# A second block whose position tables are loaded in the feed-forward stage, with a reordered latent key chain

### What does this kernel compute?

```python
for l in range(DEPTH):                                   # 2 layers
    x = x + 0.5 * swiglu_2(rms_norm_2(x, ffn1_norm[l]), ffn1_w1[l], ffn1_w3[l], ffn1_w2[l])
    h = rms_norm_2(x, mix_norm[l])
    z = h @ w_in[l]                                      # 1024 x 6752
    ...
    qa, ka = rms_norm_2(na_q ...), rms_norm_2(na_k ...)  # 8 heads of 64
    y_na = neighborhood_attention(qa, ka, va, na_rpb[l]) # scores + position bias, column window masked
    g_f = log_sigmoid(gfl @ gla_gf_up[l] + gla_gf_bias[l]) / GLA_GATE_TAU   # rank 16; g_b alike
    y_gla = rms_norm_2(gla_bidirectional(gq, gk, gv, g_f, g_b), ...) * silu(gr)
    # latent attention, 4 heads of 128 + 64
    q = rms_norm_2(rms_norm_2(c_q) @ w_uq); kv = rms_norm_2(c_kv) @ w_ukv
    k = rms_norm_2(concat(k_nope, k_rope));  q, k = rope of their last 64 columns
    y_mla = blocked_softmax_attention(q, k, v, MLA_QK_HEAD ** -0.5)
    mixed = sum(sigmoid(gates[i]) * (y_i @ w_br_i[l]))   # three branches
    x = x + mixed @ w_out[l]
    x = x + 0.5 * swiglu_2(rms_norm_2(x, ffn2_norm[l]), ffn2_w1[l], ffn2_w3[l], ffn2_w2[l])
```

### What does the change do?

The four tables of heads 0 to 3 are loaded and masked in the feed-forward stage ahead of the projection, before its fourth chunk of hidden columns, and the neighborhood scores wait for GpSimd only up to the scaling of queries and keys. Of the four filler steps ahead of the low-rank transposes of the gated linear stage, two go behind them. In the latent stage the sums of squares of the queries come before the gated linear output is transposed, the rotation of the queries goes from between the two key-value chunks to behind the sums of squares of the keys, the squares of the keys come ahead of the start of the branch, and one `prepare()` is left out.

```diff
@@ -93,7 +93,7 @@
 PIECES = 4
 
 
-GLA_FILLS = (4, 8, 12, 4)
+GLA_FILLS = (2, 8, 12, 2)
 
 
 
@@ -1193,7 +1193,7 @@
             attended["o"] = marks()
 
 
-        def ffn(ready, r, finish, following=None):
+        def ffn(ready, r, finish, following=None, meanwhile=None):
 
 
             before = marks()
@@ -1325,6 +1325,8 @@
                 gate_up(0, first[1], KD // 2, [tt])
                 hidden(0, [tt])
             for c in range(1, NF + 1):
+                if c == 3 and meanwhile is not None:
+                    meanwhile()
                 if c < NF:
                     gate_up(c, take(), 0)
                 if 1 <= c < NF:
@@ -2448,7 +2450,7 @@
             to_z = to_sbuf(lambda tt, c, n: z[:, tt, c:c + n], rs_of(0))
             q, k = heads_of(ZC["naq"], NA_H), heads_of(ZC["nak"], NA_H)
             rq, rk = rs[:, 2:2 + TT * NA_H], stat[:, 16:16 + TT * NA_H]
-            normed, loaded = [], []
+            normed = []
 
             def evac(tt, c, n, bank, full):
                 to_z(tt, c, n, bank, full)
@@ -2457,15 +2459,10 @@
                 if c == 512:
                     prepare()
                     rstd_heads((q, rq, NA_H, HD, sq), (k, rk, NA_H, HD, work2))
-                    loaded.extend(load_bias(l, h) for h in range(4))
                 elif c == 1024:
                     prepare()
                     scale_heads(q, q, rq, NA_H)
                     scale_heads(k, k, rk, NA_H)
-                    normed.append(marks())
-                    for h in range(4):
-                        mask_bias(h, loaded[h])
-                elif c == LAST_IN:
                     normed.append(marks())
             gemm(h_in, KD, NA_CHUNKS, evac, ready)
             fillers.append(gemm_steps(h_in, KD, REST_CHUNKS, evac, ready))
@@ -2474,11 +2471,17 @@
                 gc = col_of[(name, l)] % P
                 to_T(4, lambda b, tt: z[:, tt, first + b * P:first + (b + 1) * P],
                      lambda b, n: dstT[:, b:b + n, :], scale=lambda b: cols[:, 1, gc:gc + 1], after=normed[0])
-            turned = marks()
+            turned = Marks(pe_did.now(), act_did.now(), dve_did.now(), normed[0].pool)
             fill(2)
-            return turned, normed
-
-        def neighborhood(l, after, projected):
+            return turned
+
+        def first_biases(l):
+
+            got = [load_bias(l, h) for h in range(4)]
+            for h in range(4):
+                mask_bias(h, got[h])
+
+        def neighborhood(l, after):
 
             def reload(hp):
 
@@ -2531,6 +2534,7 @@
             to_T(2, lambda d, tt: z[:, tt, dirs[d][2]:dirs[d][2] + GLA_RANK],
                  lambda d, n: kT[0:GLA_RANK, 6 + d:6 + d + n, :], width=GLA_RANK, fills=GLA_FILLS[0],
                  after=Marks(begun.pe, begun.act, begun.dve, pool_did.now()))
+            fill(GLA_FILLS[3])
             got = misc_landed.now()
             g = tmp[:, :, 0:512]
             b_sum = sq[:, :, 0:512]
@@ -2967,6 +2971,13 @@
             start_gates(split[0], chunked(D)[1:2])
             while fillers:
                 fill()
+            @block.vector
+            def _(dve):
+                dve.wait_ge(*q_squared)
+                for tt in range(TT):
+                    dve.tensor_reduce(r_q[:, tt * MLA_H:(tt + 1) * MLA_H], q_squares[:, tt], AX.X,
+                                      ALU.add).then_inc(*dve_did.up())
+            power(r_q, TT * MLA_H, 1.0, None, EPS * MLA_QK)
             linear_there = turn_linear()
             before = linear_summed
 
@@ -3002,16 +3013,8 @@
                                        scale=r).then_inc(*act_did.up())
                     bank.drained = act_did.now()
             kv_chunks = chunked(MLA_H * (MLA_NOPE + MLA_V))
-            gemm(blocks_of(oT_lo, oT_lo[:, 2:4, :], 2), 2, kv_chunks[0:1], evac_kv, split[1])
-            turn_rope(l, q_rope, MLA_H, 0, Marks(q_there.pe, q_squared, q_there.dve, q_there.pool),
-                      kT[:, :, :].rearrange("p (t a) n -> p t (a n)", t=TT))
-            q_turned = Marks(q_there.pe, q_squared, dve_did.now(), q_there.pool)
-            gemm(blocks_of(oT_lo, oT_lo[:, 2:4, :], 2), 2, kv_chunks[1:2], evac_kv, split[1])
+            gemm(blocks_of(oT_lo, oT_lo[:, 2:4, :], 2), 2, kv_chunks, evac_kv, split[1])
             kv_there = marks()
-            start_branch(1, linear_there)
-            start_gates(split[0])
-            prepare()
-            turn["gentle"] = True
             k_squares = gain[:, 1, :].rearrange("p (t h w) -> p t h w", t=TT, h=MLA_H)
 
             @block.scalar
@@ -3024,6 +3027,9 @@
                         act.activation(k_squares[:, tt, 2 * hp:2 * hp + 2].rearrange("p j (m w) -> p j m w", w=HD),
                                        pair_of(k, tt, hp), ACT.Square).then_inc(*act_did.up())
             k_squared = act_did.now()
+            start_branch(1, linear_there)
+            start_gates(split[0])
+            turn["gentle"] = True
             fill(2)
 
             @block.vector
@@ -3038,15 +3044,9 @@
                     dve.tensor_scalar(rk, rk, kr_sum[:, tt:tt + 1], None, ALU.add).then_inc(*dve_did.up())
             power(r_k, TT * MLA_H, 1.0 / MLA_QK)
             k_normed = pool_did.now()
-
-            @block.vector
-            def _(dve):
-                dve.wait_ge(*q_squared)
-                for tt in range(TT):
-                    dve.tensor_reduce(r_q[:, tt * MLA_H:(tt + 1) * MLA_H], q_squares[:, tt], AX.X,
-                                      ALU.add).then_inc(*dve_did.up())
-            power(r_q, TT * MLA_H, 1.0, None, EPS * MLA_QK)
-            q_powered = pool_did.now()
+            turn_rope(l, q_rope, MLA_H, 0, Marks(q_there.pe, q_squared, q_there.dve, q_there.pool),
+                      kT[:, :, :].rearrange("p (t a) n -> p t (a n)", t=TT))
+            q_turned = Marks(q_there.pe, q_squared, dve_did.now(), q_there.pool)
 
             @block.vector
             def _(dve):
@@ -3059,7 +3059,7 @@
                     for hp in range(MLA_PAIRS):
                         by = rk[:, 2 * hp:2 * hp + 2].unsqueeze(3).broadcast_to([P, 2, MLA_NOPE // HD, HD])
                         dve.tensor_tensor(pair_of(k, tt, hp), pair_of(k, tt, hp), by, ALU.mult).then_inc(*dve_did.up())
-            k_scaled = Marks(kv_there.pe, k_squared, dve_did.now(), q_powered)
+            k_scaled = Marks(kv_there.pe, k_squared, dve_did.now(), k_normed)
             fill(2)
             gq = col_of[("mla_q", l)] % P
             to_T(MLA_H, lambda b, tt: q[:, tt, b * P:(b + 1) * P], lambda b, n: qT[:, b:b + n, :],
@@ -3072,7 +3072,8 @@
                  scale=lambda b: cols[:, 1, gk + b % 2:gk + b % 2 + 1], after=k_scaled)
             to_T(MLA_PAIRS, lambda b, tt: k[:, tt, MLA_NOPES + b * P:MLA_NOPES + (b + 1) * P],
                  lambda b, n: kT[:, MLA_H + b:MLA_H + b + n, :], after=k_scaled)
-            keyed = Marks(pe_did.now(), act_did.now(), dve_did.now(), q_powered)
+
+            keyed = Marks(pe_did.now(), act_did.now(), dve_did.now(), k_scaled.pool)
             fill(4)
             row_scale = r_q.rearrange("p (t h) -> p t h", t=TT)
             groups = []
@@ -3100,9 +3101,11 @@
             x_ready[tt][c // 512] = bank.drained = dve_did.now()
 
         ready = pre_norm(x, col_of[("ffn1_norm_2", 0)], rs[:, 0:2])
+        bias_free[:] = [marks()] * 4
         for l in range(DEPTH):
-            ready = ffn(ready, rs_of(0), add_half, lambda: begin_norm(x, col_of[("mix_norm_2", l)], rs[:, 0:2]))
-            neighborhood(l, *project(l, ready))
+            ready = ffn(ready, rs_of(0), add_half, lambda: begin_norm(x, col_of[("mix_norm_2", l)], rs[:, 0:2]),
+                        lambda: first_biases(l))
+            neighborhood(l, project(l, ready))
             last.clear()
             latent(l, *gated_linear(l))
             o = attended["o"]
```

### What did one profiled run look like?

One profiled execution on the slowest core, in us unless ns is written; L12 is line 12 of the kernel. 1 busy time (PEld: TensorE's weight loads), 2 busy tenths in 40 slices (PEclk: granted clock), 3 DMA queues, 4 the chain that ended last, 5 costly groups with the idle time before them and its releaser, 6 DMA issues.

```text
span 2117.2 us, 26909 instructions
## 1 busy us (share of the span) xinstructions
PE 2033.5 (96%) x9948; PEld 1675.8 (79%) x9948; DVE 1252.6 (59%) x1869; ACT 1043.3 (49%) x1680; POOL 146.9 (7%) x146
## 2 busy tenths in 40 slices
PE   7998899999879999999999999999999999999999
PEld 7775678887768888888778788888888877878887
DVE  5546654566765456545666865546554685775544
ACT  5545554455564445344556555435434556555443
POOL 0000000000010000000312200000000222120000
PEclk9987999999999999999999999999999999999999
DMA  8430365554236555555562545655555553435652
GB/s 289 125 112 11 128 205 185 193 188 153 67 118 199 182 191 175 192 181 178 153 202 88 179 139 179 193 184 180 193 185 188 170 184 119 159 121 179 196 181 100
DMA packets 247673, 346.13 MB, mean 163 GB/s; under 512 B 26164, under 2 KB 180088, under 8 KB 247544
## 3 DMA queue, kind: packets, MB, share of 16 engines
q1 hardware_dynamic: 246712, 342.92, 50.1%
q0 software_dynamic: 544, 1.29, 0.3%
q10 hardware_dynamic: 288, 0.21, 0.0%
HBM read 343.32 MB, written 2.33 MB: 163 GB/s over the span
## 4 chain that ended last, share of the span: by engine, by line
PE 88%; DVE 6%; ACT 3%; issue 2%; POOL 1%; DMA 0%; DVEq 0%; ACTq 0%; POOLq 0%
PE bank L666 26%; PE bank L668 26%; PE bank L667 26%; PE bank L942 2%; DVE w_lo L495 2%; PE bank L1070 1%; PE bank L1262 1%; PE bank L601 1%; ACT w_hi L507 1%; PE bank L1120 1%; POOL gain L2390 1%; PE bank L2047 1%; PE bank L1402 1%; DVE probs L1055 1%; DVE gain L1089 0%
## 5 line engine op out<-in xcount | busy, mean ns | idle before, releaser
L495 DVE TENSOR_TENSOR w_lo<-raw,w_hi 128x2048 fp32r<-128x2048 f32 (+5 forms) x491 | 743.0, 1532 | 421.5 <-ACT w_hi L507 421.2
L666 PE MATMUL bank<-w_hi,h_hi 128*128 128x512 f32 (+3 forms) x1904 | 747.2, 392 | 17.1 <-DVE w_lo L495 7.9
L507 ACT CAST w_hi<-raw 128x2048 fp32r<-128x2048 f32 (+5 forms) x491 | 620.3, 1291 | 265.0 <-PE bank L668 263.5
L668 PE MATMUL bank<-w_hi,h_lo 128*128 128x512 f32 (+3 forms) x1904 | 733.2, 385 | 0.0
L667 PE MATMUL bank<-w_lo,h_hi 128*128 128x512 f32 (+3 forms) x1904 | 732.8, 385 | 0.0
L666 PEld LDWEIGHTS bank<-w_hi,h_hi 128*128 128x128 f32 x1904 | 361.5, 190 | 90.9 <-DVE w_lo L495 5.5
L668 PEld LDWEIGHTS bank<-w_hi,h_lo 128*128 128x128 f32 x1904 | 361.1, 190 | 69.6
L667 PEld LDWEIGHTS bank<-w_lo,h_hi 128*128 128x128 f32 x1904 | 361.9, 190 | 63.9
L666 PE MATMUL bank<-w_hi,ff_hi 128*128 128x512 f32 x528 | 206.3, 391 | 0.0
L668 PE MATMUL bank<-w_hi,ff_lo 128*128 128x512 f32 x528 | 205.6, 389 | 0.0
L667 PE MATMUL bank<-w_lo,ff_hi 128*128 128x512 f32 x528 | 205.5, 389 | 0.0
(11 more groups left out here) (299 smaller groups left out, 1643.0 us busy)
## 6 DMA issues: line engine op xcount, KB each, us to landing
raw<-in_ffn_w SPq DMA_DIRECT2D x176, 512.0 KB, 4.7
raw<-in_w_in SPq DMA_DIRECT2D x48, 1024.0 KB, 5.3
raw<-in_ffn_w SPq DMA_DIRECT2D x44, 1024.0 KB, 4.9
raw<-in_ffn_wg SPq DMA_DIRECT2D x44, 512.0 KB, 4.0
raw<-in_ffn_wu SPq DMA_DIRECT2D x44, 512.0 KB, 5.0
raw<-in_ffn_wd SPq DMA_DIRECT2D x22, 1024.0 KB, 4.8
raw<-in_od_w_in SPq DMA_DIRECT2D x12, 1024.0 KB, 5.2
raw<-in_w_out SPq DMA_DIRECT2D x8, 1024.0 KB, 5.1
```

The source lines that it names most:

```text
L495: dve.tensor_tensor(lo_[:, cs], raw_[:, cs], hi[:, cs].bitcast(F32), ALU.subtract).then_inc(*dve_did.up())
L507: act.copy(hi[:, cs], raw_[:, cs]).then_inc(*act_did.up())
L666: pe.matmul(out, x_hi, u.hi[:, k, cols_], start=start, stop=False)
L668: return pe.matmul(out, x_lo, u.hi[:, k, cols_], start=False, stop=stop)
```

### How long did it take before?

| | before |
|---|---|
| median of 3 runs | 2119.77 us |
| profiled execution, span | 2117.2 us (core 0, mean granted TensorE clock 0.978) |
| TensorE busy | 2033.5 us, 96% of the span |
| VectorE busy | 1252.6 us, 59% |
| ScalarE busy | 1043.3 us, 49% |
| GpSimd busy | 146.9 us, 7% |
| DMA | 346.13 MB, mean 163 GB/s |
| chain that ended last | TensorE 88%, VectorE 6%, ScalarE 3%, issue 2%, GpSimd 1% |

### What was expected?

The second block is bound by TensorE (busy 270 of 280 us), so only idle gaps and the slow clock behind them can be won. Sum: 2 x 4.3 + 1 - 2 x 0.5 = 8.6 us, from 2119.77 to about 2111 us, range 2103 to 2117.5.

### What happened to the run time?

New time over old: 1.0014, so close to no change.

The changed kernel takes 2124.36 us (median of 20 runs) against 2120.97 us for the kernel before: slower by 3.4 us, ratio 1.0014 with a 95% interval of 1.0008 to 1.002. The time lies above the predicted range.

The account below looks back on a forecast made before the run.

Parts of the forecast that it names:

- the table loads in the feed-forward stage: 1 MB of table loads goes among weight loads that leave the queue idle between bursts; GpSimd is empty there for 182 us.
- The scores win 5.3 us a layer: First neighborhood scores: 3.97 us idle for GpSimd's masks plus about 1.3 us of slow clock, won in each layer.
- the deduction of 1 us: Neighborhood scores: 1 us taken off the 5.3 us a layer, as the transposed keys must now arrive sooner.
- The slow clock: Behind the mask gap, the first neighborhood scores run at a granted clock of 0.88, a loss of about 1.3 us.
- first low-rank wait: Low-rank gates: a 1.1 us wait for VectorE, which splits weights ahead of the copy; moved filler steps may not shorten it.
- two moved filler steps: Low-rank gates, with waits of 1.1 and 0.8 us: moving two filler steps wins 1 us in all.
- gaps are traded: Latent stage: the 3.0 us key-scaling wait eases, but query transposes wait for the later rotation; loss of 0.5 us a layer.
- the first gap: TensorE's idle 3.97 us in front of the first neighborhood scores, waiting for GpSimd's last mask; about 1.3 us of slow clock behind.
- strongest way to the other side: Query transposes wait some 6 us a layer, the clock falls; latent stage costs 7 us a layer, 2124 us; slower 0.07.

### Why was the prediction wrong?

**The main cause.** The reorder of the latent stage costs more than the earlier tables win. The changed kernel is slower by 3.4 us. With its latent stage alone on the kernel before the time is 2127.22 us (6.8 us lost); with all of the change but the latent stage it is 2117.35 us (3.1 us won). Inside the latent stage, VectorE now rotates the queries behind the sums of the keys, so the transposes of the queries stop TensorE for 5.9 us in each layer, and the granted clock behind the gap is 0.82 and 0.89. With only the rotation put back the time is 2120.42 us, 3.4 to 3.9 us better; with the preparation of a weight piece and the start of the branch put back too, it is 2116.37 us.

**"Only TensorE's idle gaps and the slow clock behind them can be won; the table loads in the feed-forward stage cost nothing."** Right. TensorE is busy for 184.00 of 184.00 us there, with GpSimd's 9.26 us of work beside it.

**"The scores win 5.3 us a layer, less 1 us for the keys that must come sooner."** The mechanism was right, its size was not. From the last scaling of the neighborhood keys to the first product of the softmax the kernel wins 1.7 us in the first layer and 2.8 in the second, where the prediction had 4.3. The mis-sized term is the deduction of 1 us. The wait for the masks (3.97 us) gave way to one of 2.53 us for VectorE, which copies the transposed keys behind a split of weights, and a later one of 1.35 us for the first softmax: 3.9 us together. The slow clock was sized a little low: 0.88 over 14 us is 1.7 us, not 1.3, and 1.6 us came back in the first layer, from the start of the first scores to that of the next, and 2.85 in the second, where the clock had been lower. So 4.0 + 1.6 - 3.9 makes the 1.7 us of the first layer. The rows that say so were there to read in the trace of the kernel before, the masks on GpSimd and VectorE's last copy of the keys:

```profile
1037.08 8.79 POOL L2390 TENSOR_TENSOR gain<-gain,const 128x256 f32<-128x256 f32 x8
1043.95 0.86 DVE L621 TENSOR_SCALAR kT<-bank,cols 128x256 f32<-128x256 f32 x2
```

The copy ends at 1044.81 us, 1.1 us before the last mask at 1045.87, and taking away one of two waits wins only up to the second.

**"The first low-rank wait may not shorten, since VectorE splits weights ahead of the copy; 1 us in all from the two moved filler steps."** The wait was read rightly: it is still 1.1 us, and that of the second layer went from 0.8 to 0.5. From the first product of the softmax to the end of the gated linear stage the profiles win 1.5 and 0.1 us, 1.6 in all, so the number came near, but not by these waits. Behind them the clock was 0.82 over 18.36 busy us in the first layer before (3.3 us) and 0.88 over 13.18 in the second (1.6 us), and 1.00 in both layers after; a new wait of 1.4 us a layer for split weights took part of that back. Whether the moved steps hold the clock up isn't shown: behind the same waits it fell in three of four cases with the old order of the filler steps (two kernels, two layers each) and in three of twelve with the new one (six kernels). With the 1.7 and 2.8 us of the scores, the stages ahead of the latent one win 3.2 and 2.8 us, 6.0 in all, where the prediction had 9.6.

**"In the latent stage gaps are traded, a loss of 0.5 us a layer."** This is the step that failed; 4.7 us a layer were lost. The trade was seen rightly: the waits for the key scaling (3.0 us a layer) went, and the query transposes came to wait for the rotation. But that wait was put at 4.6 us and was 5.9. A quarter piece of weights came ahead of the key sums: VectorE waited 1.18 us for ScalarE's rounding of it and split it in 0.73 us, so that the sums started at 1192.96 us, though the squares that they add had ended at 1191.77: 1.2 us of the 1.3 us that were missing. And the sum left out the slow clock behind the gap, though it had priced one behind the first gap: 3.0 us in the first layer, by a clock of 0.82 over 16.58 us, and 1.8 us in the second, by 0.89 over 16.40.

The prediction had named this very course as its strongest way to the other side, with 7 us a layer and a time of 2124 us. The course is what happened; that its time is so near the measured 2124.36 us is luck, as two errors cancel: 4.7 us a layer were lost, not 7, and 6.0 us were won ahead of it, not 9.6.

### What carries over to other kernels?

Before you price a wait, look for the next release on the same instruction: the gain ends at the second of the two, and both stand in the trace. When a chain on a busy engine is reordered to bring one consumer forward, list every other consumer of what is moved back, and write down when each will ask for it; here a wait of 3.0 us for the keys was exchanged for one of 5.9 us for the queries. Add to each gap what the clock costs behind it: here 3.0 and 1.8 us more. Work of an engine that runs in program order includes the weight splits between the steps of a chain, so a filler step is of use only if its operands were split ahead of the chain: with the rotation back, two more filler steps ahead of the key transposes turned a wait of 2.9 us into one of 6.2 us, and 2120.42 us into 2124.78.

### What did the runs show of the hardware?

A gap of about 3 us in front of TensorE drew a slow clock in some cases and not in others. Ahead of the key transposes the kernel before idled 2.99 and 3.03 us and had a clock of 1.00 behind both gaps, with the twelve transposes in 1.50 us. With the old latent stage in the changed kernel, a gap of 3.02 us was followed by 1.50 us and one of 3.01 us by 2.20 us. With the rotation put back, gaps of 2.87 and 2.91 us were followed by 2.79 and 2.12 us, and with the preparation and the start of the branch back too, gaps of 2.92 and 2.95 us by 2.79 us each. After gaps of 5.9 us and more, in the three kernels with the late rotation, the same count took 2.79 us each time.

A shorter gap is no surety either. Ahead of the neighborhood scores TensorE idled 2.53 to 2.58 us in the six kernels with the early tables, once in each of two layers: the sixteen matmuls behind it took 2.00 us nine times and 2.67 to 3.34 us three times. In the kernel before, where they waited 3.97 us, they took 3.08 and 3.79 us. And behind the low-rank wait of 1.14 us the kernel before ran at a granted clock of 0.50 from 1116 to 1120 us, the lower of the clock's two levels of 1.2 and 2.4 GHz.

How long the clock stays low varies too. Up to the latent stage of the first layer the kernel before and the one with only its latent stage changed run the same instructions, and both wait 1.14 us at the low-rank gates; from the transposes ahead of that wait on, the clock over the next 14.13 us was 0.76 in one and 0.88 in the other. The Trainium skill, in "TensorE: Matmul & The Clock Gate", Part 1, says that the point at which the clock rises to full speed varies from run to run. These two traces agree: in the first the products behind the wait are slow up to about 1121.6 us, 8.0 us behind its end, in the second up to about 1120.1 us, 4.9 us behind it.

A slow stretch behind a gap ahead of the key or query transposes cost about 1.4 to 4.4 us (its busy time times the missing share of the clock), where the whole change cost 3.4 us. So a gap that may or may not draw the slow clock blurs the price of a change of this size. Each profile is of one execution; how much of the spread of the medians comes from this was not measured.
